# Attention scores from unpadded keys in row pairs of 64 partitions, five route tiles a block, P V of two blocks at a time

## What was changed

Scores: `kpad` becomes `kT`, the keys once and without zeros. For a pair `p` of head pairs, TensorE issues four matmuls of 64 partitions x 256 columns, alternating between partitions 0 to 63 (kv head 0) and 64 to 127 (kv head 1), each half into a bank of its own. From stage 4 on all eight of a block are issued after route tile 5j (before: one after each of four route tiles, blocks 4 tiles apart). P V of blocks 0 and 1 is issued after route tile 14, that of blocks 2 and 3 after the last Q tile; the odd blocks take banks of other pools. K of the next stage moves ahead of the P_A merge, on TensorE, ScalarE and GpSimd. Two of the four `x_gain` steps move from the P_B merge to route tiles 8 and 13, and all eight output seeds stand behind the K eviction.

```diff
-            seq += [(s + 1, S_Q)] * later + [(s, S_PA)] + [(s + 1, S_KV)] * later + [(s, S_WO), (s, S_WO + 1)]
+            seq += [(s + 1, S_Q), (s + 1, S_KV)] * later + [(s, S_PA), (s, S_WO), (s, S_WO + 1)]
...
-    kpad = [sb("kpad%d" % l, [128, 2, 640], BF16) for l in range(2)]
+    kT = [sb("kT%d" % l, [128, 640], BF16) for l in range(2)]
...
     def attn_at(s, i):
-        o = 0 if s < EARLY else 1
-        pv = [j for j in range(4) if 4 * j + 8 + o == i]
-        turn = [j for j in range(4) if 4 * j + 6 + o == i]
-        norm = [j for j in range(4) if 4 * j + 3 == i]
-        sc = [(j, c) for j in range(4) for c in range(4) if 4 * j - 1 + c == i]
+        if s < EARLY:
+            pv = [j for j in range(4) if 4 * j + 8 == i]
+            turn = [j for j in range(4) if 4 * j + 6 == i]
+        else:
+            pv = {14: [0, 1], 23: [2, 3]}.get(i, [])
+            turn = [j for j in range(4) if 5 * j + 7 == i]
+        n = 4 if s < EARLY else 5
+        norm = [j for j in range(4) if n * j + 3 == i]
+        at = (-1, 0, 1, 2) if s < EARLY else (0, 1, 2, 2)
+        sc = [(j, t) for j in range(4) for t in range(4) if n * j + at[t] == i]
+    def pairs_at(s, i):
+        if s < EARLY:
+            return [(j, p) for j in range(4) for p in range(2) if 4 * j - 1 + 2 * p == i]
+        return [(j, p) for j in range(4) for p in range(2) if 5 * j == i]
...
-            at = (("pb", 0), ("pb", 2), ("pb", 4), ("pb", 6))
+            at = (("pb", 0) if s < EARLY else ("r", 8), ("pb", 2) if s < EARLY else ("r", 13), ("pb", 4), ("pb", 6))
...
-        def scores(s, j, c):
-            b, freed = banks.take("S" if s < EARLY else "S2", ("sc", s, j, c), p_ev(s, 8 * j + 2 * c + 1))
...
-            e.matmul(ps[b][:], qT[:, j, c, :], kpad[l][:, :, j * 128:(j + 2) * 128], start=True,
-                     stop=True).then_inc(sc_mm.sem)
+        def scores(s, j, p):
+            l, bank = stages[s][1], []
+            for hk in range(2):
+                t = 2 * p + hk
+                b, freed = banks.take("S" if s < EARLY else "S2", ("sc", s, j, t), p_ev(s, 8 * j + 2 * t + 1))
...
+            for c in range(2):
+                for hk in range(2):
+                    r = slice(64 * hk, 64 * hk + 64)
+                    i = e.matmul(ps[bank[hk]][:, c * 256:(c + 1) * 256], qT[r, j, 2 * p + c, :],
+                                 kT[l][r, j * 128:(j + 2) * 128], start=True, stop=True)
...
         def pv(s, j):
-            b, freed = banks.take("O", ("pv", s, j), pvx_ev(s, j))
+            odd = s >= EARLY and j % 2 == 1
+            b, freed = banks.take("O" if not odd else "A" if j == 1 else "Q2", ("pv", s, j), pvx_ev(s, j))
...
             if s + 1 < NS:
                 q_part(s + 1)
+                k_part(s + 1)
             else:
-                pv(s, 3)
+                for c in range(4):
+                    attn(s, 20 + c)
             for m in range(8):
                 merge(s, S_PA, m)
             if s + 1 < NS:
-                kv_part(s + 1)
+                v_part(s + 1)
...
-                    if s >= EARLY:
-                        turn(s, i // 4)
+                if s >= EARLY and i in (4, 9, 14):
+                    turn(s, i // 5)
...
             load((S_PB, s))
+            if s >= EARLY:
+                turn(s, 3)
```

More of the change, by code:

```diff
@@ L270, in build @@
     tu_mm, pv_mm, cc_mm = event("tu_mm", 4), event("pv_mm", 4), event("cc_mm")
-    q_ev, k_ev, vb_ev, u_ev = event("q_ev", 4), event("k_ev", 2), event("vb_ev", 4), event("u_ev", 4)
+    q_ev, k_ev, vb_ev, u_ev = event("q_ev", 4), event("k_ev"), event("vb_ev", 4), event("u_ev", 4)
     gb_ev, ga_ev, r_ev, x_ev = event("gb_ev", 4), event("ga_ev", 4), event("r_ev", 16), event("x_ev", 8)
@@ L414, in attn_at @@
     def attn_at(s, i):
-        o = 0 if s < EARLY else 1
-        pv = [j for j in range(4) if 4 * j + 8 + o == i]
-        turn = [j for j in range(4) if 4 * j + 6 + o == i]
-        norm = [j for j in range(4) if 4 * j + 3 == i]
-        sc = [(j, c) for j in range(4) for c in range(4) if 4 * j - 1 + c == i]
+        if s < EARLY:
[8 more added lines that the diff above has]
+        sc = [(j, t) for j in range(4) for t in range(4) if n * j + at[t] == i]
         return pv, turn, norm, sc
+    def pairs_at(s, i):
+        if s < EARLY:
+            return [(j, p) for j in range(4) for p in range(2) if 4 * j - 1 + 2 * p == i]
+        return [(j, p) for j in range(4) for p in range(2) if 5 * j == i]
     def p_turned(s, j):
         return d_pk[j % 2], 16 * (2 * (s - EARLY) + j // 2 + 1)
-    def last_pv(s):
-        return "q", 0 if s < EARLY else 1
     def residual_in(s, j):
@@ L499, in q_part, with k_part, v_part @@
                     extra(s - 1, ("q", c))
-        def kv_part(s):
-            features(s, S_KV, 0, ("k", s), k_mm, k_ev(s, 1), pool=wide(s), wd=256)
+                    attn(s - 1, 20 + c)
+        def k_part(s):
+            features(s, S_KV, 0, ("k", s), k_mm, k_ev(s), pool=wide(s), wd=256)
+        def v_part(s):
             n = slabs.at[s, S_KV]
@@ L557, in sgu @@
             i.then_inc(sg_mm.sem)
-        def scores(s, j, c):
-            l = stages[s][1]
-            b, freed = banks.take("S" if s < EARLY else "S2", ("sc", s, j, c), p_ev(s, 8 * j + 2 * c + 1))
[L562 to L565, removed]
-            if carries(s):
-                w.wait_ge(*kc_ev(carried[s], 1))
-            e.matmul(ps[b][:], qT[:, j, c, :], kpad[l][:, :, j * 128:(j + 2) * 128], start=True,
-                     stop=True).then_inc(sc_mm.sem)
+        def scores(s, j, p):
[3 more added lines that the diff above has]
+                b, freed = banks.take("S" if s < EARLY else "S2", ("sc", s, j, t), p_ev(s, 8 * j + 2 * t + 1))
+                if freed:
+                    w.wait_ge(*freed)
+                bank.append(b)
+            w.wait_ge(*q_ev(s, 2 * p + 1))
+            w.wait_ge(*k_ev(s))
+            if carries(s):
+                w.wait_ge(*kc_ev(carried[s], 0))
+            for c in range(2):
[3 more added lines that the diff above has]
+                                 kT[l][r, j * 128:(j + 2) * 128], start=True, stop=True)
+                    if c == 1:
+                        i.then_inc(sc_mm.sem)
         def turn(s, j):
@@ L597, in attn @@
         def attn(s, i):
-            pvs, turns, _, scs = attn_at(s, i)
+            pvs, turns, _, _ = attn_at(s, i)
             for j in pvs:
@@ L603, in attn @@
                     turn(s, j)
-            for j, c in scs:
-                scores(s, j, c)
+            for j, p in pairs_at(s, i):
+                scores(s, j, p)
         def merge(s, k, m):
@@ L609, in merge @@
             mm, out, src = (pb_mm, pbx_ev, gbT2[s % 2]) if k == S_PB else (pa_mm, pax_ev, gaT2[s % 2])
-            b, freed = banks.take("W" if k == S_PB else wide(s), (k, s, m), out(s, m))
+            b, freed = banks.take(wide(s, "Q2" if k == S_PB else "W2"), (k, s, m), out(s, m))
             w.wait_ge(*freed)
@@ L627, in extra @@
                 sgu_consts(0)
-            if here == last_pv(s):
-                pv(s, 3)
         w.wait_ge(msk_ev.sem, MSK_IDENT)
@@ L635, in tensor @@
         q_part(0)
-        kv_part(0)
+        k_part(0)
+        v_part(0)
         for s in range(NS):
@@ L763, in kv_part, with scores @@
             if carries(s):
[L764 to L772, removed]
+                w.wait_ge(*kc_ev(carried[s], 0))
+            e.activation(out=kT[l][:, 128:640], in_=ps[banks.of["k", s]][:], func=AF.Identity,
+                         bias=bfm(l, B_K)).then_inc(k_ev.sem)
+        def scores(s, j, t):
+            q, b = j % 2, banks.of["sc", s, j, t]
             o = ps[b][:].rearrange("p (h b k) -> p h b k", h=2, b=2)
-            w.wait_ge(*nm_ev(s, 4 * j + c))
+            w.wait_ge(*nm_ev(s, 4 * j + t))
             if s == 0:
@@ L780, in scores @@
                 w.wait_ge(*p_turned(s - 1, j + 2))
-            for hk in range(2):
-                i = 2 * c + hk
-                e.activation(out=Pq[:, q, hk * 4 + c, :], in_=o[:, hk, 1, :], func=AF.Exp, scale=0.125,
+            for c in range(2):
+                i = 2 * t + c
+                e.activation(out=Pq[:, q, t % 2 * 4 + t // 2 * 2 + c, :], in_=o[:, c, 1, :], func=AF.Exp, scale=0.125,
                              bias=nmx[:, q, i:i + 1], accum_out=den[:, q, i:i + 1]).then_inc(p_ev.sem)
@@ L790, in attn @@
                 e.activation(out=esk[:, j % 2, :], in_=esk[:, j % 2, :], func=AF.Exp).then_inc(ek_ev.sem)
-            for j, c in scs:
-                scores(s, j, c)
+            for j, t in scs:
+                scores(s, j, t)
         def extra(s, here):
@@ L897, in scalar @@
             for m in range(8):
+                if m % 2:
+                    attn(s, 16 + m // 2)
                 extra(s, ("pb", m))
@@ L900, in scalar @@
                 q_part(s + 1)
+                k_part(s + 1)
             for m in range(8):
                 extra(s, ("pa", m))
[L903 to L908, removed]
```

(36 more changed lines are left out.)

## The program it belongs to

```python
def _swa_sinks(q, k, v, sinks):      # 8 query heads, 2 kv heads, head size 64, blocks of 128 queries
    ...                              # kk, vv: the block's keys and values and those of the block before
    scores = jnp.einsum('bnqhgd,bnkhd->bnhgqk', qb, kk).astype(jnp.float32) * scale
    ...                              # band: each query sees the 128 last keys
    m = jnp.maximum(jnp.max(scores, axis=-1, keepdims=True), sink)
    p = jnp.exp(scores - m)
    denom = jnp.sum(p, axis=-1, keepdims=True) + jnp.exp(sink - m)
    out = jnp.einsum('bnhgqk,bnkhd->bnqhgd', (p / denom).astype(vv.dtype), vv)

for l in range(DEPTH):
    q, k, v, g_a, u_b, v_b, g_b, r_a, r_b = _split_cols(x @ w_in[l] + b_in[l])
    y_a = _swa_sinks(q, k, v, sinks[l]) * jax.nn.silu(g_a)
    y_b = _chunked_sgu(jax.nn.gelu(u_b), jax.nn.gelu(v_b), ...) * jax.nn.silu(g_b)
    merged = jax.nn.sigmoid(r_a) * (y_a @ p_a[l]) + jax.nn.sigmoid(r_b) * (y_b @ p_b[l])
    x = _layernorm(ALPHA * x + merged @ w_out[l] + b_out[l], ln_g[l], ln_b[l])
```

## The kernel as it stood

| | |
|---|---|
| time, median of 3 (range) | 3323.77 us (3321.8 to 3325.03) |
| the profiled execution, its own time | 3342.12 us |
| its span, slowest core (all cores) | 3340.6 us (3308.8 to 3340.6) |
| granted TensorE clock, cores 0 to 3 / cores 4 to 7 (medians) | 0.996 / 0.989 |
| TensorE matmul busy | 3273.9 us (98%) |
| VectorE / ScalarE / GpSimd busy | 2290.0 (69%) / 1990.5 (60%) / 902.6 us (27%) |
| chain that ended last | PE 89%, DMA 3%, DVE 3%, issue 2%, ACT 2%, POOL 1% |

### Its profile

One profiled execution on the slowest core, in us unless ns is written; L12 is line 12 of the kernel. 1 busy time (PEld: TensorE's weight loads), 2 busy tenths in 40 slices (PEclk: granted clock), 3 DMA queues, 4 the chain that ended last, 5 costly groups with the idle time before them and its releaser, 6 DMA issues.

```text
span 3340.6 us, 58868 instructions; the slowest of 8 cores (3308.8 to 3340.6 us)
## 1 busy us (share of the span) xinstructions
PE 3273.9 (98%) x16448; PEld 1499.8 (45%) x16448; DVE 2290.0 (69%) x5136; ACT 1990.5 (60%) x4463; POOL 902.6 (27%) x904
## 2 busy tenths in 40 slices
PE   5999999999999999999999999999999999999997
PEld 2444444444444444444444444444444444444443
DVE  3566777666676667776667767677766677676667
ACT  4555456666556655656655666566666566666653
POOL 1222241322322223312233212332213322133242
PEclk9999999999999999999999999999999999999999
DMA  9977956765766657666676665765566655577553
GB/s 189 204 216 150 250 167 193 218 179 174 197 189 213 172 179 214 191 187 183 193 221 191 175 193 171 229 208 165 178 182 218 218 167 177 177 214 218 164 164 118
DMA packets 329691, 635.55 MB, mean 190 GB/s; under 512 B 243360, under 2 KB 243872, under 8 KB 273952
## 3 DMA queue, kind: packets, MB, share of 16 engines
q1 hardware_dynamic: 324048, 602.21, 59.5%
q0 software_dynamic: 4320, 28.58, 5.4%
q10 hardware_dynamic: 1008, 0.99, 0.1%
HBM read 540.74 MB, written 61.87 MB: 180 GB/s over the span
## 4 chain that ended last, share of the span: by engine, by line
PE 89%; DMA 3%; DVE 3%; issue 2%; ACT 2%; POOL 1%; DVEq 0%; ACTq 0%; SPq 0%; POOLq 0%
PE ps L469 50%; PE ps L619 13%; PE ps L523 13%; PE ps L542 6%; PE ps L568 3%; PE ps L592 2%; PE ps L509 2%; DMA PT<-Pq 1%; PE ps L555 1%; DMA tRb<-wpk 1%; DMA xres<-x 1%; POOL Pq L1373 0%; ACT Pq L783 0%; POOL xres L1328 0%; DVE nmx L1038 0%
## 5 line engine op out<-in xcount | busy, mean ns | idle before, releaser
L469 PE MATMUL ps<-xT,ring 128*128 128x512 bf16 x8016 | 1855.2, 380 | 5.1 <-ACT tRb L893 4.0
L469 PEld LDWEIGHTS ps<-xT,ring 128*128 128x128 bf16 x8016 | 779.0, 98 | 929.6 <-issue 52.6
L1373 POOL TENSOR_TENSOR Pq<-Pq,rcp 128x512 bf16<-128x512 bf16 x256 | 261.3, 1041 | 1344.2 <-DVE rcp L1063 1344.2
L783 ACT ACTIVATE Pq<-ps,nmx 128x128 bf16<-128x128 f32 x1024 | 370.1, 372 | 281.3 <-DVE nmx L1041 277.7
L523 PE MATMUL ps<-ring,tRb 128*128 128x512 bf16 x2016 | 451.1, 385 | 1.1 <-DVE tRb L1106 1.1
L523 PEld LDWEIGHTS ps<-ring,tRb 128*128 128x128 bf16 x2016 | 198.3, 99 | 239.7 <-issue 33.7
L1038 DVE TENSOR_REDUCE nmx<-ps 128x2 f32<-128x256 f32 x512 | 217.6, 425 | 53.9 <-DVE ps L1034 1.4
L1034 DVE COPY_PREDICATED ps<-upper,ps 128x256 f32<-128x256 uint16 x496 | 208.9, 421 | 47.4 <-PE ps L568 43.8
L1326 POOL TENSOR_TENSOR xres<-xres,gb 128x512 f32<-128x512 f32 x144 | 179.2, 1272 | 229.0 <-DVE tRb L1106 228.9
L619 PE MATMUL ps<-gbT,ring 128*128 128x512 bf16 x1024 | 233.7, 379 | 0.0
L725 ACT ACTIVATE ps<-gb 128x512 f32<-128x512 f32 x256 | 146.9, 594 | 137.9 <-DVE tRa L1103 121.9
(11 more groups left out here) (135 smaller groups left out, 3951.2 us busy)
## 6 DMA issues: line engine op xcount, KB each, us to landing
ring<-ws SPq DMA_DIRECT2D x376, 1024.0 KB, 5.8
xres<-x SPq DMA_DIRECT2D x64, 512.0 KB, 10.3
y<-xres SPq DMA_DIRECT2D x60, 512.0 KB, 5.2
stg<-x SPq DMA_DIRECT2D x56, 512.0 KB, 5.1
ring<-wpk POOLq DMA_DIRECT2D x18, 1024.0 KB, 14.2
ws<-ring SPq DMA_DIRECT2D x18, 1024.0 KB, 14.5
ring<-ws SPq DMA_DIRECT2D x29, 512.0 KB, 3.8
gb<-wpk POOLq DMA_DIRECT2D x3, 1024.0 KB, 11.1
```

The lines of the kernel that those rows point to most:

```text
L469: i = e.matmul(ps[b][:], sl[:, kc, col * 128:(col + 1) * 128], xT[:, kc, :], start=kc == 0, stop=kc == 7)
L783: e.activation(out=Pq[:, q, hk * 4 + c, :], in_=o[:, hk, 1, :], func=AF.Exp, scale=0.125, bias=nmx[:, q, i:i + 1], accum_out=den[:, q, i:i ...
L1373: e.tensor_tensor(out=p, in0=p, in1=r.unsqueeze(2).to_broadcast([128, 4, 128]), op=ALU.mult).then_inc(pn_ev.sem)
```

## On the chip

Change in run time: +10.3%.

The changed kernel takes 3666.8 us, the median of 4 runs, against 3324.4 us before on the same chips: a ratio of 1.103 (95% interval 1.101 to 1.105), so 342 us slower. The profiled execution took 3663.8 us.

The account below looks back on a forecast made before the run. The prediction took TensorE, busy 98% of the span, as the bound: 20 us saved on scores and 12 on P V, less 6 us of new waits, made -26 us, so 3298 us, range 3280 to 3334.

Parts of the forecast that it names:

- Halves of 64 partitions run side by side: Late blocks' score matmuls on TensorE: 0.68 us a block, 0.18 less than before; 20 us saved over 112 blocks.
- The prediction's own terms, 0.43 and 0.22: Scores on TensorE: 0.43 us for four half-length passes side by side, about 0.22 us for going to narrow matmuls and back.
- One switch saved for each two blocks of P V: P V on TensorE, two blocks at a time: one switch of 0.22 us saved for each of 56 pairs, 12 us.
- ScalarE keeps up: Five route tiles and four score tiles take ScalarE 6.3 us, with a gain step 7.7, of about 9.3 us.
- I allow 0.2 us a late stage: Allowance for new waits in the late stages, 6 us added in all.
- The strongest way to the other side: Partition halves don't overlap: scores take 0.86 + 0.22 us a block, adding 25 us; 3343 us. Slower by over 0.2%: chance 0.15.

## Review

### Why the prediction was wrong

The prediction was 3298 us (3280 to 3334), 26 us faster; the change takes 3666.8 us, 342 us slower (ratio 1.103, 1.101 to 1.105).

The main cause is an order on VectorE. In the new schedule the mask of block j's transposed P and the last two score tiles of block j+1 fall into one slot, and VectorE takes the mask first. The mask waits for a DMA, and that for GpSimd, the sums and the exponentials of its own block. Before, the mask of block j stood ahead of the scores of block j+2, so this chain had two blocks' time to come round; now it must come round in one. The trace shows 11.44 us for a turn and 9.29 us for a block on TensorE. The late exponentials stand ahead of ScalarE's route tiles, those hold the banks that TensorE asks for next, and TensorE waits 259 us. Its clock falls as well, from medians of 0.996 and 0.989 to 0.964 and 0.965, and on core 0 the matmuls took 91 us longer for less work. With those two steps of VectorE turned round and nothing else, the kernel took 3447.1 us (1.0375 of before): 217 of the 342 us came back. The Trainium skill, page "Perfetto Trace Analysis", section "Tensor Engine Instruction (MATMUL, LD_WEIGHTS)", states that ScalarE, VectorE and GpSimd work strictly first in, first out. The trace agrees: VectorE stood 3.16 us at one mask with ready scores behind it.

The second cause is the distance of five tiles, which carries the last block's scores, mask and sums into the P_B merge, a stretch of 6.9 us on TensorE. Eight merge steps of 0.69 us, three score tiles of 1.16 us and a mask of 1.49 us are 10.5 us on VectorE there. With the order turned, the blocks four tiles apart and the masks in the slots that go with it, the kernel took 3375.9 us, another 73 us less, and the P_B merge waited for exponentials no more. With three banks in place of seven for the P_B merge (order turned, five tiles) it took 3450.9 us, the same as with the order turned alone (ratios 1.0377 and 1.0375): the wait moved from exponentials to VectorE's merge steps.

The steps of the prediction, one by one:

- Halves of 64 partitions run side by side, a block's scores take 0.68 us in place of 0.86: right. The trace has 0.65 us, so 0.21 x 112 = 24 us saved where 20 were forecast. The prediction's own terms, 0.43 and 0.22, already make 0.65; it gave no row for the 0.03 more. With the pairs alone, on the old schedule, a group of four took 0.43 us, two groups a block as long as the 0.86 us of before, and the kernel took the same time (1.0012, 0.9999 to 1.0026).
- One switch saved for each two blocks of P V, 12 us: right. In the changed schedule with the order turned, four route tiles and two blocks of P V take 8.00 us in one stage; less 32 matmuls of 0.216 us, P V has 1.09 us, against 2 x 0.65 before; 0.21 us on each of 56 pairs are 12 us. With the line above that is about 35 us of work gone from TensorE.
- ScalarE keeps up, 7.7 us of work in 9.3 us: right as a count of work, and beside the point. ScalarE was busy 54% of the span. It came late since it waited for VectorE: its exponentials stood for the maxima of the scores for 491.8 us, before the change for 277.7 us.
- "I allow 0.2 us a late stage" for new waits: this is the step that failed. The new waits of TensorE are 9.3 us a late stage, not 0.2, and the lower clock that came with them had no term in the sum. The allowance was made of three waits, each judged by itself (four score banks wanted at once, P of block 3 transposed late, P V of two blocks weighed with the gate just before the P_A merge). None of them is the main one. The order of mask and scores in a shared slot, which the diff fixes by `5 * j + 7` and `n * j + 2`, wasn't followed through the engines.
- The strongest way to the other side, halves that don't overlap, 3343 us: it didn't occur, and the way that did wasn't among those named.

What stays open: the 52 us by which the kernel with four tiles and turned order stands above before. Its trace has 61.1 us of waits of route tiles and 23.0 us of the scores, both on ScalarE. All four score tiles of a block at once, P V of two blocks at a time, the place of K and the two gain steps in the route tiles are all still in it, and none was taken out alone there. With VectorE's order and the five tiles as in the changed kernel, moving the two gain steps out of the route tiles changed nothing (3670.3 us). One more candidate is VectorE itself. There the mask stands right behind the reciprocal that releases GpSimd's division, the two run at the same time, and both get slower (below): the 224 mask steps took 192.7 us, with the order turned alone 155.1. A kernel with four tiles and the mask ahead of the sum, as before the change, wasn't run.

### What to carry to other kernels

When a change moves slots, write down for each in-order engine which step stands ahead of which, and follow the loop through all engines: if step A waits for a DMA and stands ahead of B, and B feeds the next A, the time of one turn must be less than the time in which the bounding engine brings the next block (here it was 11.44 us against 9.29). A count of busy time doesn't show that, here 63% on VectorE and 54% on ScalarE. A wait that is put down to one engine's bank (ScalarE's exponentials) can start two engines away, and changing the pool then renames it (76.5 us on ScalarE's exponentials became 92.7 us on VectorE's merge steps, at the same time of the kernel); the chain of waits in order of time shows where it starts.

### What the runs showed of the hardware

Narrow matmuls paid for going over by the group, in both forms and both lengths seen here. Going over to 64-partition rows and back cost about 0.22 us (0.43 us for a group of four whose columns need 0.21 if the halves run side by side), the same as for the 64-column form of P V (0.65 us for four where 0.43 are needed). Groups of eight paid it once: 0.65 us for the scores of a block where 0.43 are needed, 1.09 us for P V of two blocks where 0.86 are.

VectorE and GpSimd slowed each other. With blocks four tiles apart and the turned order, a mask follows the reciprocal that GpSimd's division waits for, and both run at the same time. The timeline of that kernel, where they overlap:

```profile
1668.70 0.20 DVE L1077 RECIPROCAL rcp<-den 128x8 f32<-128x8 f32 x1
...
1668.82 2.12 DVE L1100 TENSOR_TENSOR PT<-PT,tri 128x1024 bf16<-128x1024 bf16 x2
1669.05 2.79 POOL L1387 TENSOR_TENSOR Pq<-Pq,rcp 128x512 bf16<-128x512 bf16 x2 [5.77 <-DVE rcp L1077]
```

Alone the two masks take 1.49 us and the two divisions 2.04 us. Over the kernel the mean of a mask step was 860 ns in place of 692 and that of a division 1190 ns in place of 1041, the values with the order turned alone. The Trainium skill, page "GPSIMD Engine Reference", section "Specifications", states that GpSimd's SBUF interfaces are shared with VectorE, with contention when VectorE has two SBUF inputs; the mask has two, and the trace agrees.
